# Averages of the keys' squares: two single-pass products of split squares in place of one fp32 product

**Trace summary.** One profiled execution on the slowest core, in us unless ns is written; L12 is line 12 of the kernel. 1 busy time (PEld: TensorE's weight loads), 2 busy tenths in 40 slices (PEclk: granted clock), 3 DMA queues, 4 the chain that ended last, 5 costly groups with the idle time before them and its releaser, 6 DMA issues.

```text
span 380.0 us, 7472 instructions; the slowest of 8 cores (376.5 to 380.0 us)
## 1 busy us (share of the span) xinstructions
PE 360.8 (95%) x3024; PEld 347.5 (91%) x3024; DVE 191.1 (50%) x546; ACT 107.9 (28%) x214; POOL 1.8 (0%) x11
## 2 busy tenths in 40 slices
PE   0999998896999999999999999999999999999997
PEld 0999997895999999999989698999999999999997
DVE  1228879857899997879771230533222222210000
ACT  2323386535454234331168131213000000000000
POOL 0000000000000000000000000000000000000000
PEclk9999999998999999999999999999999999999999
DMA  7999998857797046030099965689999999999950
GB/s 181 312 338 342 325 324 293 277 188 213 227 194 231 3 121 235 1 121 1 2 258 327 307 236 167 204 270 280 295 294 288 303 277 295 290 270 277 310 163 14
DMA packets 24265, 86.00 MB, mean 226 GB/s; under 512 B 2948, under 2 KB 5124, under 8 KB 23832
## 3 DMA queue, kind: packets, MB, share of 16 engines
q1 hardware_dynamic: 23944, 84.87, 72.1%
q10 hardware_dynamic: 288, 0.66, 0.8%
HBM read 83.92 MB, written 7.08 MB: 239 GB/s over the span
## 4 chain that ended last, share of the span: by engine, by line
PE 78%; DMA 6%; DVE 6%; ACT 4%; SPq 3%; DVEq 2%; issue 1%; ACTq 0%
PE ps L526 46%; DMA raw<-weights 6%; PE ps L479 4%; PE ps L481 4%; PE ps L480 4%; PE ps L498 4%; PE ps L496 4%; PE ps L497 4%; PE ps L456 2%; SPq L358 1%; DVE conv L953 1%; PE ps L554 1%; PE ps L574 1%; DVE wlo L887 1%; ACT whi L702 1%
## 5 line engine op out<-in xcount | busy, mean ns | idle before, releaser
L526 PE MATMUL ps<-nx,raw 128*128 128x132 f32 x704 | 79.5, 276 | 0.0
L526 PEld LDWEIGHTS ps<-nx,raw 128*128 128x128 f32 x704 | 79.4, 190 | 0.0
L953 DVE SCALAR_TENSOR_TENSOR conv<-ubuf,vec,conv 128x128 f32<-128x128 f32 x240 | 71.1, 347 | 5.3 <-issue 1.0
L526 PE MATMUL ps<-xw,raw 128*128 128x162 f32 x256 | 38.7, 314 | 9.5 <-DMA raw<-weights 9.5
L526 PEld LDWEIGHTS ps<-xw,raw 128*128 128x128 f32 x256 | 38.0, 200 | 9.7 <-DMA raw<-weights 8.8
L526 PE MATMUL ps<-xn,raw 128*128 128x132 f32 x352 | 43.2, 281 | 1.0 <-DVE qT L938 1.0
L526 PEld LDWEIGHTS ps<-xn,raw 128*128 128x128 f32 x352 | 42.0, 194 | 2.3 <-DVE qT L938 1.4
L526 PE MATMUL ps<-ax,raw 128*128 128x132 f32 x352 | 39.8, 276 | 0.0
L526 PEld LDWEIGHTS ps<-ax,raw 128*128 128x128 f32 x352 | 39.7, 190 | 0.0
L479 PE MATMUL ps<-whi,xhi 128*128 128x256 f32 (+1 forms) x120 | 34.7, 289 | 0.0
L481 PE MATMUL ps<-whi,xlo 128*128 128x256 f32 (+1 forms) x120 | 33.6, 280 | 0.0
(11 more groups left out here) (174 smaller groups left out, 446.6 us busy)
## 6 DMA issues: line engine op xcount, KB each, us to landing
raw<-weights SPq DMA_DIRECT2D x127, 512.0 KB, 5.9
kvs<-cache SPq DMA_DIRECT2D x7, 584.0 KB, 7.7
xs<-x SPq DMA_DIRECT2D x4, 896.0 KB, 10.0
raw<-weights SPq DMA_DIRECT2D x8, 384.0 KB, 4.8
kcT<-kcT SPq DMA_DIRECT2D x1, 1152.0 KB, 11.3
vc<-vc SPq DMA_DIRECT2D x1, 1152.0 KB, 14.4
kvs<-cache SPq DMA_DIRECT2D x1, 1016.0 KB, 12.8
xg<-xg ACTq DMA_DIRECT2D x2, 324.0 KB, 6.7
```

What stands on the lines that cost most here:

```text
L526: mm = T.matmul(bank(u), raw[n % NRAW][:, o:o + P], x[:, k, :], start=k == 0, stop=k == nk - 1)
L953: V.scalar_tensor_tensor(dst, src, w, dst, ALU.mult, ALU.add)
```

**Old kernel.**

| what | value |
|---|---|
| runs of the kernel | 382.84, 414.51, 434.07 us |
| profiled execution, its own time | 381.79 us |
| span of that execution, slowest core | 380.0 us |
| spans of the 8 cores | 376.5 to 380.0 us |
| TensorE busy (matmul) | 360.8 us, 95% |
| VectorE busy | 191.1 us, 50% |
| ScalarE busy | 107.9 us, 28% |
| granted TensorE clock of the cores | 0.995 to 0.996 |
| average over heads (L456), TensorE | 36 instructions for 18 units, median 430 ns |

**Computes.**

```python
def rms_norm(x, w):
    xf = x.astype(jnp.float32)
    y = xf * lax.rsqrt(jnp.mean(xf * xf, axis=-1, keepdims=True) + RMS_EPS)
    return (y * w.astype(jnp.float32)).astype(x.dtype)
...
    z = xn @ w_in
    q = z[..., o:o + D_ATT].reshape(*lead, N_GROUPS, HEADS_PER_GROUP, HEAD_DIM); o += D_ATT
    k = z[..., o:o + D_ATT].reshape(*lead, N_GROUPS, HEADS_PER_GROUP, HEAD_DIM); o += D_ATT
...
    q = rms_norm(q, q_norm_w)
    k = rms_norm(k, k_norm_w)
```

**Modification.** The squares of a key unit are written a second time by ScalarE, in fp32r (the high half). VectorE subtracts this from the fp32 square and gets the low half, which lies at the same address as the fp32 square. The averaging matrix is copied once to an fp32r tile. TensorE multiplies it by the high and by the low half, into the same bank. The subtraction for unit s-1 stands in VectorE's step s behind the normalisation of unit s-2. The queries keep the fp32 product.

```diff
+    headmeanr = perm("headmeanr", [P, P], F32R)
+    sqh = [perm(f"sqh{i}", [P, 344], F32R) for i in range(2)]
+
+    sql = [at(f"sql{i}", [P, 344], F32R, cursor[0] + i * size([P, 344])) for i in range(2)]
     sq = [perm(f"sq{i}", [P, 344]) for i in range(2)]
...
         def head_mean(u):
             q, w = norm_no(u), width(u)
+            if q >= 2:
+                pe.wait_ge(s_krs, q - 1)
+            if UNITS[u][0] == "k":
+                if u == U_K0:
+                    pe.wait_ge(s_hmr, 1)
+                pe.wait_ge(s_ksql, q - norm_no(U_K0) + 1)
+                T.matmul(ps[:, 4 + q % 2, 0:w], headmeanr[:, :], sqh[q % 2][:, 0:w], start=True, stop=False)
+                T.matmul(ps[:, 4 + q % 2, 0:w], headmeanr[:, :], sql[q % 2][:, 0:w], start=False, stop=True).then_inc(s_ksum, 1)
+                return
             pe.wait_ge(s_ksq, q + 1)
             if q == 0:
                 pe.wait_ge(s_qkw, 48)
-            if q >= 2:
-                pe.wait_ge(s_krs, q - 1)
             T.matmul(ps[:, 4 + q % 2, 0:w], headmean[:, :], sq[q % 2][:, 0:w], start=True, stop=True).then_inc(s_ksum, 1)
...
                 A.activation(sq[q % 2][:, 0:w], bank(u), ACT.Square).then_inc(s_ksq, 1)
+                if kind == "k":
+                    A.activation(sqh[q % 2][:, 0:w], bank(u), ACT.Square).then_inc(s_ksqh, 1)
...
             if s == U_Q:
                 act.preload_act_table_set("natural_log_exp_and_others")
+                act.wait_ge(s_qkw, 48)
+                A.copy(headmeanr[:, :], headmean[:, :]).then_inc(s_hmr, 1)
...
+        def square_lo(u):
+            q, w = norm_no(u), width(u)
+            dve.wait_ge(s_ksqh, q - norm_no(U_K0) + 1)
+            V.tensor_tensor(sql[q % 2][:, 0:w], sq[q % 2][:, 0:w], sqh[q % 2][:, 0:w].bitcast(F32), ALU.subtract).then_inc(s_ksql, 1)
...
             if s >= 2 and s - 2 in NORMS:
                 head_norm(s - 2)
+            if s >= 1 and s - 1 < NU and UNITS[s - 1][0] == "k":
+                square_lo(s - 1)
             for i in SPLIT_AT.get(s, []):
                 split_lo(i)
```

More of the change, by code:

```diff
@@ L270, in build @@
     s_ksq, s_ksum, s_krs, s_kout = (sem(n) for n in ("s_ksq", "s_ksum", "s_krs", "s_kout"))
+    s_ksqh, s_ksql, s_hmr = sem("s_ksqh"), sem("s_ksql"), sem("s_hmr")
     s_qblk0, s_qblk = sem("s_qblk0"), sem("s_qblk")
```

**Forecast.** TensorE was taken to bound the kernel where the change acts, VectorE nearly as full; +2.3 (first group) + 2.7 (second) - 1.5 (third) = +3.5 us on 382.84 us gave 386.3 us, range 381.5 to 391.5 us.

**Effect.** The kernel now needs 1.2% more time.

| what | before | after |
|---|---|---|
| median of six runs | 392.27 us | 392.23 us |
| lowest run | 381.81 us | 386.90 us |
| ratio, from the runs named below | 1 | 1.012 (95% interval 1.0082 to 1.0157) |
| span of the profiled execution, slowest core | 380.0 us | 384.9 us |
| VectorE busy | 191.1 us | 196.4 us |

In three of the six runs on either side the cores of one die had a lower granted clock and took longer, which lifts both medians, so this ratio and every later time and ratio come from the other runs: here 381.81, 382.84 and 383.98 us before, 386.90, 387.48 and 388.02 us after. The change makes the kernel 1.2% slower, 4.6 us by the means of these runs (387.5 and 382.9 us). That is within 2%, but clear of the noise.

The account below looks back on a forecast made before the run.

Parts of the forecast that it names:

- the base of the sum: Whole kernel: the sum of +3.5 us was put on 382.84 us, the fastest run before, giving 386.3 us.
- The subtraction's own time: VectorE, each of twelve key pieces: estimated at 0.42 us for 264 columns and 0.5 us for 344.
- First group: First key pieces: TensorE waits for the late subtraction, 2.3 us lost, and the weight load behind keeps the loss.
- Second group: Four key pieces: four subtractions move VectorE's end from 122.1 to 124.0 us; TensorE loses 2.9 us, less 0.25.
- this term of the sum: Waits of TensorE for the subtraction in the first two key groups: 2.3 us and 2.9 us.
- Third group: Last six key pieces: VectorE has idle time, subtractions come about a microsecond ahead, six products save 1.5 us.
- The rival: Second group's VectorE lag carried into the third: six pieces wait about 0.8 us each, about 392 us; over 2% slower, 0.13.

**Why the forecast held in direction and kind, and missed in its range.**

The main cause of the outcome is TensorE's wait for the low half of the squares, which VectorE makes behind the work that is already in its queue. With the subtractions made but waited for by no product, the kernel took 380.2 us; with the wait it took 387.5 us; the kernel before took 382.9 us. The wait costs 7.3 us, the cheaper products save 2.7 us, and 4.6 us are lost.

- The forecast said that the time grows by 0.9%, since the new product can't start before a subtraction for which VectorE is late. It grew by 1.2% (interval 0.8 to 1.6%). Direction, cause and size of the ratio held.
- The forecast said 386.3 us with a range to 391.5 us, and the median of six runs was 392.23 us, outside. The step that failed is the base of the sum, "on 382.84 us, the fastest run before". The first three runs before, which were known, had a median of 414.51 us, and the six had 392.27 us. The fastest run was no stand-in for a median. Put on the mean of the three runs before that the ratio of 1.012 rests on, the same sum gives 382.9 + 3.5 = 386.4 us, where 387.5 us was measured.
- The subtraction's own time was estimated at 0.42 us for 264 columns and 0.5 us for 344. It took 0.42 and 0.51 us. The row that it was said to come from, 1.22 us for 1,024 columns, would give in proportion only 0.31 us for 264; a line through that row and the 2.02 us for 1,792 columns gives 0.43 us.
- First group (two of the twelve key pieces): the forecast had TensorE wait 2.3 us for the second piece, and the load of weights behind it move by as much. The wait there was 2.32 us. A wait of 0.81 us ahead of the first key product was left out, and so was a wait of 1.0 us for the weights' low half that went away in exchange. That the two nearly cancel was luck. The load started 1.7 us late.
- Second group (four pieces): the forecast had 2.9 us lost at its last piece. The slowest core waited 2.36 us at the third of four pieces, core 0 waited 3.9 us in three pieces. For both groups the forecast had 2.3 + 2.9 = 5.2 us of waits. With the fp32 product put back and the wait kept the kernel lost 389.0 - 382.9 = 6.1 us. So this term of the sum was too small by 0.9 us. (The 7.3 us above are more, since the waits also swallow what the products of these two groups would save.)
- In the slowest core 1.5 us of the loss against before went to 48 products behind a 4.4 us wait, with a granted clock of 0.50, and 0.8 us to a slower load. Neither needs the subtraction: with the subtractions left out, the slowest core took 7.86 us for the same products and 5.37 us for the load (7.95 and 5.27 us with the change), and the kernel took 380.4 us.
- Third group (six pieces): the forecast had six products save 1.5 us. That held. The subtractions come in time there, two single-pass products take 0.32 us of the chain in place of 0.58 us, and with the fp32 product put back but the wait kept the kernel was 1.5 us slower (389.0 us).
- The rival, that the lag is carried into the third group so that six pieces wait there, did not happen: the slowest core has three such waits in all, two in the first group and one in the second, and from 130 to 172 us no core has any.
- The saving of all twelve products where nothing waits is 2.7 us, or 0.7%. That was the most that the change could bring.

**What to carry to other kernels.**

A product that becomes cheaper by splitting its operand gets a new supplier. Ask first when that supplier is free, not how long its instruction takes: here 0.42 us of work began 4.2 us after its operand was ready, and held TensorE up for 2.3 us. In this kernel the place in VectorE's list mattered more than the load on it: with the subtractions made but waited for by no product the kernel took 380.2 us (380.4 us without them), and with the subtraction moved to the head of VectorE's step the loss of 1.2% shrank to 0.2%, with not one instruction less. And size the prize before the risk: twelve products at 0.26 us could never give more than 0.8% of 383 us.

**What was not expected of the hardware.**

The dip of the granted clock behind the long wait for the squared inputs was not the same in all cores. After the change core 7 waited 4.4 us there and then had a clock of 0.50 to about 99 us, while core 0 waited 2.4 us at the same place and kept 1.00. In the span they differ by 384.9 - 381.2 = 3.7 us, although core 0 had the longer waits for subtractions (7.0 against 5.5 us). So the sum of waits doesn't order the cores of one execution.

Such a dip also stands behind a wait for the subtraction. Core 5 after, behind its 2.3 us wait in the first group:

```profile
76.00:78.00 2.00, 1.65 (x11) 0.80 0.95 312
78.00:80.00 2.00, 2.00 (x11) 0.50 0.38 155
80.00:82.00 2.00, 2.00 (x17) 0.85 0.01 4
```

Cores 1, 4 and 6 have one at the same place, while cores 0, 2, 3 and 7 waited as long there and kept 1.00 behind it. Before, no core fell below 1.00 from 66 to 82 us or from 94 to 172 us. What these dips add to the time was not tested by itself.
